# Router logits computed inside the output-product stage, weights loaded early into dead memory, row buffers cleared by GpSimd

## The chip, the cores and the metric

The kernel runs on one core of a Trainium2 chip. A core has a matrix engine (TensorE, called PE in the profile), a vector engine (VectorE, DVE), an activation engine (ScalarE, ACT), a general engine (GpSimd, POOL) and an engine that mainly starts transfers (SyncE, SP). Each runs its own instruction list in order and meets the others only at semaphores. The metric is the device time of one execution in microseconds. Less is better.

## The reference, cut to what matters

One layer of a decoder works on 512 prompt tokens and 8 sample tokens. After three token mixers it merges their outputs, multiplies by `w_o`, adds the residual and normalises. The result `h` feeds a mixture of experts:

```python
h = layer_norm(x * DN_ALPHA + merged @ w_o, ln1_g, ln1_b)
scores = sigmoid(x2d @ w_router)                  # x2d is h, 520 x 1024; w_router 1024 x 64
biased = scores + router_bias
# the best 4 of 8 groups of experts by the sum of their two best, then the best 8 experts in them
top_w = scores of the chosen, normalised, * ROUTE_SCALE
routed = sum over the chosen experts of top_w * ((silu(h @ w_gate[e]) * (h @ w_up[e])) @ w_down[e])
shared = (silu(h @ w_sh_gate) * (h @ w_sh_up)) @ w_sh_down
y = layer_norm(h * DN_ALPHA + routed + shared, ln2_g, ln2_b)
```

The products `h @ w_router` (the logits) and the three of the shared expert are what the change is about. Everything is float32.

## The kernel before, in words

The program is a row of stages, each a function that gives every engine its own list. Between two stages all engines meet: `end_phase` (line 2515) clears the stage's semaphores and lets no engine go on before all have come. Four stages matter here.

*The merge* (`phase_merge`) reads the attention outputs `g.OT`, 12 chunks of 128 partitions by 520 tokens, for the last time. *The output product* (`phase_out`, line 1653) goes over five token tiles, four of 128 tokens and one of 8. For each tile PE multiplies by `w_o` (L1692), DVE adds the residual and normalises (L1741 to L1650; ACT gives the inverse root, L1726 and L1727), PE transposes the normalised rows `g.H` (L1702) and ACT copies them from PSUM (the matrix engine's result memory, eight banks) into `g.XT` (L1721). `g.XT` is `h` with channels on partitions, which any product with `h` needs as its operand. The order on PE is written out by hand: three products, transposes of tile 0, product 3, transposes 1, product 4, transposes 2, 3 and 4. Transposes of even and odd tiles go to different pairs of banks. SP writes the rows to a scratch tensor (L1678).

*Routing* (`phase_route`, line 1757) first loads the router's weights (L1797), the shared expert's (L1799 and L1800), and then the weights of the first four experts (L1750 and L1754). PE computes all logits (L1810), then the gate and up products of the shared expert for tiles 0 and 1 (`gate_up`, L1819), then transposes the labels (L1847), and goes on with `gate_up`, ranks (L1862 to L1868) and the shared expert's down product (L1841). ACT takes the sigmoid of the logits (L1892, L1893), for which it first loads a table. DVE clears four row buffers `g.xg` (L1939), prepares small constants (L1940 to L1951), waits for the scores, and runs a long chain: it adds the bias (L1953), selects groups and experts, makes labels (L1990), waits for PE to transpose them (copy at L1997), and sorts them into lists of tokens (L2001 to L2021). GpSimd then gathers the rows of the first four experts (L1929).

*The experts* (`phase_moe`) loop over 64 experts with four sets of weight buffers.

The merge's `g.OT` and the projections `g.PT` are allocated in a scope (`mix`) that ends after the output product, so the router stage's weights lie in memory freed by it.

Of the kernel before, what the change touches and what calls it, by code (L numbers as in the profile page):

```python
# [16 lines left out]
ACT = mybir.ActivationFunctionType  # L17
AX = mybir.AxisListType

P = 128  # L20
D = 1024
KC = D // P
SEQ = 512
NB = 8
# [1628 lines left out]
def phase_out(nc, g, x):  # L1653
# [4 lines left out]
         "h_stored", "out_link", "out_act_link"))  # L1658
    s_in = [g.sem(f"out_in{i}_loaded") for i in range(4)]
    tiles = tok_tiles()  # L1660
    with ExitStack() as ctx:
        sb = lambda n, sh: ctx.enter_context(nc.sbuf_tensor("out_" + n, sh, F32))
        W, xr = g.BW, sb("x", [P, 2, D])
        gain, shift, stats, agg, rstd = sb("gain", [P, D]), sb("shift", [P, D]), sb("stats", [P, 2, 6]), sb("agg", [P, 2]), sb("rstd", [P, 1])
        block = ctx.enter_context(nc.Block())

        @block.sync
        def _(sp):
            sp.dma_start(gain[:, :], x["ln1_g"].partition_broadcast(P)).then_inc(s_in[2], 16)
            sp.dma_start(shift[:, :], x["ln1_b"].partition_broadcast(P)).then_inc(s_in[3], 16)  # L1670
            for t, (t0, m) in enumerate(tiles):
                if t >= 2:
                    sp.wait_ge(s_pre, t - 1)
                src = x["x_prompt"][0, t0:t0 + m, :] if t < NT else x["x_sample"].rearrange("b o d -> (b o) d")
                sp.dma_start(xr[0:m, t % 2, :], src).then_inc(s_in[t % 2], 16)
            for t, (t0, m) in enumerate(tiles):
                sp.wait_ge(s_h, t + 1)
                sp.dma_start(g.h_dram[t0:t0 + m, :], g.H[0:m, t, :]).then_inc(s_st, 16)  # L1678
            sp.wait_ge(s_st, 16 * 5)

        @block.tensor
        def _(pe):
# [13 lines left out]
            def transposes(t):  # L1696
                t0, m = tiles[t]
                pe.wait_ge(s_h, t + 1)
                if t >= 2:
                    pe.wait_ge(s_cp, t - 1)  # L1700
                for k in range(KC):
                    ins = nc.tensor.transpose(g.PS[:, 4 + 2 * (t % 2) + k // 4, (k % 4) * P:(k % 4) * P + m], g.H[0:m, t, k::KC],  # L1702
                                              g.ident[0:m, 0:m])
                ins.then_inc(s_tp, 1)

            for t in range(5):
                product(t)
                if t >= 2:
                    transposes(t - 2)
            transposes(3)  # L1710
            transposes(4)

        @block.scalar
        def _(act):
            link = Link(act, s_al)

            def copy_ht(t):
                t0, m = tiles[t]
                act.wait_ge(s_tp, t + 1)
                src = g.PS[:, 4 + 2 * (t % 2):6 + 2 * (t % 2), :].rearrange("p b (k m) -> p (b k) m", m=P)[:, :, 0:m]  # L1720
                nc.scalar.activation(g.XT[:, :, t0:t0 + m], src, ACT.Copy).then_inc(s_cp, 1)  # L1721
# [35 lines left out]
def phase_route(nc, g, x):  # L1757
# [4 lines left out]

    names = ("w_loaded", "init", "tok0", "logits_done", "scores_ready", "chosen", "ranks_done", "labels_ready", "labels_turned", "labels_copied",
             "over_ready", "over_t", "table_spread", "table_t", "slots_ready", "gcol_ready", "link",
             "gu_done", "sg_ready", "su_ready", "sh_ready", "ht_done", "ht_copied", "y_done", "y_copied",
             "sw_loaded", "x_zeroed")
    s = {n: g.sem("rt_" + n) for n in names}
    tiles = tok_tiles()
    with ExitStack() as ctx:
        sb = lambda n, sh, d=F32: ctx.enter_context(nc.sbuf_tensor("rt_" + n, sh, d))  # L1770
        wr = sb("wr", [P, KC, NE])
        wgu, wd = sb("wgu", [P, 2, KC, DE]), sb("wd", [P, 2, D])
        SC, BI, M, DP, T1 = (sb(n, [P, 5, NE]) for n in ("SC", "BI", "M", "DP", "T1"))
# [21 lines left out]
        @block.sync  # L1795
        def _(sp):
            sp.dma_start(wr[:, :, :], x["w_router"].rearrange("(p k) n -> p k n", k=KC)).then_inc(s["w_loaded"], 16)  # L1797
            for j, w in enumerate((x["w_sh_gate"], x["w_sh_up"])):
                sp.dma_start(wgu[:, j, :, :], w.rearrange("(p k) f -> p k f", k=KC)).then_inc(s["sw_loaded"], 16)  # L1799
            sp.dma_start(wd[:, :, :], x["w_sh_down"].rearrange("(p j) n -> p j n", j=2)).then_inc(s["sw_loaded"], 16)  # L1800
            for b in range(NW):
                expert_gate_up(sp, x, g.WG[b], slice(b, b + 1), g.s_gu[b])
                expert_down(sp, x, g.WD[b], slice(b, b + 1), g.s_d[b])

        @block.tensor
        def _(pe):
            pe.wait_ge(s["w_loaded"], 16)
            for t, (t0, m) in enumerate(tiles):
                for k in range(KC):
                    ins = nc.tensor.matmul(g.PS[0:m, 0, t * NE:(t + 1) * NE], g.XT[:, k, t0:t0 + m], wr[:, k, :],  # L1810
                                           start=k == 0, stop=k == KC - 1)
            ins.then_inc(s["logits_done"], 1)

            def gate_up(t):
# [17 lines left out]
            def down(t):  # L1832
                t0, m = tiles[t]
                pe.wait_ge(s["ht_copied"], t + 1)
                if t >= 2:
                    pe.wait_ge(s["y_copied"], t - 1)
                if t == 1:
                    pe.wait_ge(s["slots_ready"], 1)
# [31 lines left out]

            pe.wait_ge(s["sw_loaded"], 48)
            for t in range(2):
# [16 lines left out]
        def _(act):  # L1889
            act.wait_ge(s["logits_done"], 1)  # L1890
            act.wait_ge(s["init"], 1)
            nc.scalar.activation(SC[:, 0:4, :], g.PS[:, 0, 0:4 * NE].rearrange("p (t e) -> p t e", e=NE), ACT.Sigmoid).then_inc(s["scores_ready"], 1)  # L1892
            nc.scalar.activation(SC[0:NB, 4, :], g.PS[0:NB, 0, 4 * NE:5 * NE], ACT.Sigmoid).then_inc(s["scores_ready"], 1)  # L1893
            for t, (t0, m) in enumerate(tiles):
# [21 lines left out]
        def _(pool):  # L1916
# [3 lines left out]
            pool.iota(lowi[:, :, :], pattern=[[1, NG], [-1, NG]], base=0, channel_multiplier=0).then_inc(s["tok0"], 1)  # L1920
            pool.iota(toki[:, :, :], pattern=[[P * TOPK, 5], [1, TOPK]], base=0, channel_multiplier=TOPK).then_inc(s["tok0"], 1)
            pool.wait_ge(s["slots_ready"], 1)
            for u in range(NW):
# [10 lines left out]
        def _(dve):  # L1934
            link = Link(dve, s["link"])
            V = nc.vector
            dve.wait_ge(s["tok0"], 2)
            for u in range(NW):
                V.memset(g.xg[u][:, :, :], 0.0).then_inc(s["x_zeroed"], 1)  # L1939
            V.tensor_copy(g.otok[:, :, :], toki[:, :, :])  # L1940
# [565 lines left out]
def build(nc, x, y, stop=99):  # L2506
# [19 lines left out]
    with ExitStack() as ctx:  # L2526
# [16 lines left out]
        g.didx, g.otok, g.otok4, g.quarter = sb("over_index", [P, 5, TOPK], I32), sb("over_rows", [P, 5, TOPK]), sb("over_tokens", [P, 5]), sb("quarter", [P, 1])  # L2543
        g.XT = sb("XT", [P, KC, T])
        with ExitStack() as mix:
            ms = alloc(mix)
            g.OT, g.PT = ms("OT", [P, 12, T]), ms("PT", [P, NCH, T])
            with ExitStack() as att:
# [100 lines left out]
```

## Time and profile before

| what | value |
|---|---|
| median of 3 runs | 1840.32 us (1839.0 to 1842.73) |
| the profiled execution: its own time | 1840.18 us |
| its span, from the first instruction to the last | 1838.4 us |
| output product, first product to the first transfer of routing | 928.4 to 1009.4 us |
| routing, to the first transfer of the expert stage | 1009.4 to 1103.6 us |
| expert loop, first product to last | 1105.4 to 1763 us |

### The profile page before, as it was taken

Reading aid. Unit: us, or ns where it says so; the run is one execution under the profiler, and the core shown is the slowest. Engines: PE = TensorE matmul, PEld = TensorE weight load, DVE = VectorE, ACT = ScalarE, POOL = GpSimd, SP = SyncE. Lnnn points to the kernel's source line nnn. Section 1 sums busy time; section 2 is a strip of 40 time slices with the busy share of each in tenths; the row PEclk is TensorE's granted clock in tenths of the full one; section 3 lists DMA queues with packets and bytes.
Section 4 is the critical chain, followed back from the end, with each engine's and each line's share of the span. In section 5 each row is a group of like instructions: output and inputs, shape, how many; then the busy total and the mean of one; then the engine's idle time right before and its main releaser. Section 6 shows DMA issues by size and latency. Waiting matters only on the chain. (4 is left out here: it accounts for less than half of the span.)

```text
span 1838.4 us, 25350 instructions
## 1 busy us (share of the span) xinstructions
PE 1738.0 (95%) x9940; PEld 1328.1 (72%) x9940; DVE 643.9 (35%) x1091; ACT 320.3 (17%) x595; POOL 415.1 (23%) x569
## 2 busy tenths in 40 slices
PE   7999998998889999998998989999999999999958
PEld 6887774556679999887843637777777777777833
DVE  1371003446546664271333653222222222222107
ACT  0000001434532121313001011111111111111111
POOL 3010000110023332000000024544444444443200
PEclk8999998999989999999999789999999999999979
DMA  6676424002010000334221807999999999999647
GB/s 211 197 234 207 139 91 144 12 12 69 23 47 1 7 19 1 81 90 151 79 69 50 345 21 269 362 352 369 364 360 367 368 356 359 352 360 358 262 156 306
DMA packets 106893, 350.16 MB, mean 190 GB/s; under 512 B 17046, under 2 KB 38606, under 8 KB 87741
## 3 DMA queue, kind: packets, MB, share of 16 engines
q1 hardware_dynamic: 86644, 301.37, 45.1%
q0 software_dynamic: 20176, 47.80, 7.3%
q8 instruction: 49, 0.80, 0.2%
q14 instruction: 24, 0.19, 0.0%
HBM read 331.39 MB, written 34.05 MB: 199 GB/s over the span
## 5 line engine op out<-in xcount | busy, mean ns | idle before, releaser
L2204 PE MATMUL PS<-w_gu,moe_xt 128*96 128x128 f32 x2048 | 383.9, 274 | 0.0
L2203 PE MATMUL PS<-moe_xt,w_gu 128*128 128x96 f32 x1920 | 348.2, 263 | 3.9 <-DVE moe_xt L2315 3.9
L2203 PEld LDWEIGHTS PS<-moe_xt,w_gu 128*128 128x128 f32 x1920 | 291.1, 192 | 21.8 <-issue 21.8
L2204 PEld LDWEIGHTS PS<-w_gu,moe_xt 128*96 128x96 f32 x2048 | 254.8, 165 | 0.0
L352 PE MATMUL PS<-XT,in_w 128*128 128x260 f32 x1024 | 229.8, 386 | 2.0 <-PEq L2518 2.0
L2215 PE MATMUL PS<-w_d,moe_ht 128*96 128x512 f32 x512 | 230.4, 593 | 0.4 <-issue 0.4
L352 PEld LDWEIGHTS PS<-XT,in_w 128*128 128x128 f32 x1024 | 194.7, 191 | 36.2 <-issue 6.6
L2122 POOL DMA_INDIRECT rows<-scratch_h,gather_index x180 | 184.0, 1022 | 91.1 <-POOL gather_index L2115 51.5
L2215 PEld LDWEIGHTS PS<-w_d,moe_ht 128*96 128x96 f32 x512 | 78.6, 163 | 103.1 <-issue 103.1
L2321 DVE TENSOR_TENSOR moe_h<-moe_sg,PS 96x128 f32<-96x128 f32 x64 | 18.1, 283 | 349.4 <-ACT moe_sgt L2269 349.4
L2127 POOL DMA_INDIRECT scratch_expert_rows<-moe_y,moe_scol x64 | 61.0, 953 | 294.4 <-DVE moe_xt L2315 170.2
L790 PE MATMUL PS<-XT,VT 128*128 128x260 f32 x384 | 94.0, 405 | 7.5 <-DMA VT<-in_w_in 6.2
L2315 DVE STREAM_TRANSPOSE moe_xt<-rows 128x768 f32<-128x768 f32 x64 | 100.3, 1568 | 2.0 <-PEq L2518 2.0
L2272 ACT ACTIVATE moe_y<-PS 96x1024 f32<-96x1024 f32 x64 | 65.3, 1021 | 196.4 <-PE PS L2215 196.4
L790 PEld LDWEIGHTS PS<-XT,VT 128*128 128x128 f32 x384 | 77.1, 203 | 23.6 <-DMA VT<-in_w_in 6.7
L1612 PE MATMUL PS<-OT,branch_w 128*128 128x260 f32 x384 | 85.9, 387 | 4.8 <-DMA branch_w<-in_w_br_sb 4.8
L1612 PEld LDWEIGHTS PS<-OT,branch_w 128*128 128x128 f32 x384 | 74.0, 193 | 16.8 <-DMA branch_w<-in_w_br_sb 5.2
L2268 ACT ACTIVATE moe_sg<-PS 96x128 f32<-96x128 f32 x64 | 17.5, 273 | 373.9 <-PE PS L2206 373.9
L1366 POOL TENSOR_TENSOR gdn_MS<-gdn_MT,LM 128x1024 f32<-128x1024 f32 x24 | 58.8, 2453 | 89.2 <-PE PS L1157 82.9
L1692 PE MATMUL PS<-branch_w,PT 128*128 128x512 f32 (+1 forms) x160 | 70.9, 604 | 2.3 <-PEq L2518 2.3
L2318 DVE COPY moe_ht<-PS 128x96 f32<-128x96 f32 x64 | 16.5, 258 | 160.4 <-PE PS L2210 160.4
L740 POOL TENSOR_SCALAR_AFFINE_SELECT sb_sp<-sb_sp 128x128 f32<-128x128 f32 x32 | 8.2, 292 | 242.7 <-DVE sb_sp L722 242.7
(442 smaller groups left out, 2081.6 us busy)
## 6 DMA issues: line engine op xcount, KB each, us to landing
w_gu<-in_w_exp_gate SPq DMA_DIRECT2D x64, 1024.0 KB, 9.5
w_gu<-in_w_exp_up SPq DMA_DIRECT2D x64, 1024.0 KB, 12.4
w_d<-in_w_exp_down SPq DMA_DIRECT2D x64, 1024.0 KB, 6.5
in_w<-in_w_in SPq DMA_DIRECT2D x16, 1024.0 KB, 7.1
fin_row<-scratch_expert_rows SPq DMA_DIRECT2D x16, 1024.0 KB, 19.3
OT<-in_cache_sb_k SPq DMA_DIRECT2D x24, 256.0 KB, 3.6
OT<-in_cache_sb_v SPq DMA_DIRECT2D x24, 256.0 KB, 3.0
in_q_spread<-scratch_q POOLq DMA_DIRECT2D x16, 256.0 KB, 4.6
```

What stands on the lines that cost most here:

```text
L352: ins = nc.tensor.matmul(g.PS[:, 2 * c + h, 0:TH], W[n // 2 % 2][:, k, c * P:(c + 1) * P], g.XT[:, k, h * TH:(h + 1) * TH], start=k == 0, ...
L790: ins = self.nc.tensor.matmul(g.PS[:, self.bank + h, 0:TH], self.bufs[c // 2 % 2][:, k, (c % 2) * P:(c % 2 + 1) * P], g.XT[:, k, h * TH:(h ...
L1366: pool.tensor_tensor(MS[l % 2][:, :, :], MT[t % 2][:, :, :], mask_bc(g.LM[:, l + 1, :]), ALU.mult).then_inc(s["ms_ready"], 1)
L1612: ins = nc.tensor.matmul(g.PS[:, 2 * (n % 3) + h, 0:TH], W[br][:, c, j * P:(j + 1) * P], g.OT[:, 4 * br + c, h * TH:(h + 1) * TH], start=c ...
L1692: ins = nc.tensor.matmul(g.PS[0:m, 2 * (t % 2) + h, :], g.PT[:, MERGED[k], t0:t0 + m], W[k // 4][:, k % 4, h * 512:(h + 1) * 512], start=k ...
L2122: pool.indirect_dma_start(out=xg[u][:, q, :], out_offset=None, in_=h_quarters, in_offset=bass.IndirectOffsetOnAxis(ap=gcol[u][:, q:q + 1], ...
L2127: pool.indirect_dma_start(out=g.y_dram, out_offset=bass.IndirectOffsetOnAxis(ap=scol[b][0:CAP, :], axis=0), in_=yy[b][:, :], in_offset=Non ...
L2203: nc.tensor.matmul(col_major, WG[w][:, j, k, P:2 * P], xt[b][:, k, :], start=first, stop=False)
L2204: nc.tensor.matmul(row_major, xt[b][:, k, :], WG[w][:, j, k, 0:P], start=False, stop=False)
L2215: ins = nc.tensor.matmul(rows_of(b)[:, h, :], ht[b][:, j, :], WD[w][:, j, h * 512:(h + 1) * 512], start=j == 1, stop=j == 0)
L2272: return nc.scalar.activation(yy[b][:, :].rearrange("p (b n) -> p b n", b=2), rows_of(b), ACT.Copy)
L2315: return nc.vector.transpose(xt[b][:, :, :].rearrange("p k (q j) -> p q k j", j=32), xg[u][:, :, :].rearrange("p q (i k) -> p q k i", k=KC))
```

## The change

The 40 instructions for the logits move from routing into the output product's stage, between the transposes; they write bank 6. All transposes there now use banks 4 and 5, and wait for the copy of the tile before. The router's weights are loaded into a new buffer of that stage and the shared expert's into `g.OT`, which now lives as long as the kernel; SP issues these four loads after the rows of tile 1. Routing keeps no buffers for these weights (`wgu` and `wd` are now names for `g.WSG` and `g.WSD`) and no waits on them. Its sigmoid reads bank 6 and waits only for GpSimd's first fill. GpSimd instead of DVE clears the row buffers. The first down product waits for the sigmoids, since it writes bank 6.

```diff
@@ -1657,10 +1657,11 @@
     s_in = [g.sem(f"out_in{i}_loaded") for i in range(4)]
+    s_wr, s_sw = g.sem("out_router_loaded"), g.sem("out_shared_w_loaded")
     tiles = tok_tiles()
...
         sb = lambda n, sh: ctx.enter_context(nc.sbuf_tensor("out_" + n, sh, F32))
-        W, xr = g.BW, sb("x", [P, 2, D])
+        W, xr, wr = g.BW, sb("x", [P, 2, D]), sb("router", [P, KC, NE])
@@ -1673,9 +1674,15 @@
                 sp.dma_start(xr[0:m, t % 2, :], src).then_inc(s_in[t % 2], 16)
+                if t == 1:
+                    sp.dma_start(wr[:, :, :], x["w_router"].rearrange("(p k) n -> p k n", k=KC)).then_inc(s_wr, 16)
+                    for j, w in enumerate((x["w_sh_gate"], x["w_sh_up"])):
+                        sp.dma_start(g.WSG[:, j, :, :], w.rearrange("(p k) f -> p k f", k=KC)).then_inc(s_sw, 16)
+                    sp.dma_start(g.WSD, x["w_sh_down"].rearrange("(p j) n -> p j n", j=2)).then_inc(s_sw, 16)
             for t, (t0, m) in enumerate(tiles):
...
                 sp.dma_start(g.h_dram[t0:t0 + m, :], g.H[0:m, t, :]).then_inc(s_st, 16)
+            sp.wait_ge(s_sw, 48)
             sp.wait_ge(s_st, 16 * 5)
@@ -1696,19 +1703,34 @@
                 pe.wait_ge(s_h, t + 1)
-                if t >= 2:
-                    pe.wait_ge(s_cp, t - 1)
+                if t >= 1:
+                    pe.wait_ge(s_cp, t)
                 for k in range(KC):
-                    ins = nc.tensor.transpose(g.PS[:, 4 + 2 * (t % 2) + k // 4, (k % 4) * P:(k % 4) * P + m], g.H[0:m, t, k::KC],
+                    ins = nc.tensor.transpose(g.PS[:, 4 + k // 4, (k % 4) * P:(k % 4) * P + m], g.H[0:m, t, k::KC],
                                               g.ident[0:m, 0:m])
                 ins.then_inc(s_tp, 1)
+
+            def logits(t):
+
+                t0, m = tiles[t]
+                pe.wait_ge(s_cp, t + 1)
+                if t == 0:
+                    pe.wait_ge(s_wr, 16)
+                for k in range(KC):
+                    nc.tensor.matmul(g.PS[0:m, 6, t * NE:(t + 1) * NE], g.XT[:, k, t0:t0 + m], wr[:, k, :],
+                                     start=k == 0, stop=k == KC - 1)
...
                     transposes(t - 2)
+            logits(0)
+            logits(1)
             transposes(3)
+            logits(2)
+            logits(3)
             transposes(4)
+            logits(4)
@@ -1717,7 +1739,7 @@
                 act.wait_ge(s_tp, t + 1)
-                src = g.PS[:, 4 + 2 * (t % 2):6 + 2 * (t % 2), :].rearrange("p b (k m) -> p (b k) m", m=P)[:, :, 0:m]
+                src = g.PS[:, 4:6, :].rearrange("p b (k m) -> p (b k) m", m=P)[:, :, 0:m]
                 nc.scalar.activation(g.XT[:, :, t0:t0 + m], src, ACT.Copy).then_inc(s_cp, 1)
@@ -1794,23 +1815,12 @@
         def _(sp):
-            sp.dma_start(wr[:, :, :], x["w_router"].rearrange("(p k) n -> p k n", k=KC)).then_inc(s["w_loaded"], 16)
-            for j, w in enumerate((x["w_sh_gate"], x["w_sh_up"])):
-                sp.dma_start(wgu[:, j, :, :], w.rearrange("(p k) f -> p k f", k=KC)).then_inc(s["sw_loaded"], 16)
-            sp.dma_start(wd[:, :, :], x["w_sh_down"].rearrange("(p j) n -> p j n", j=2)).then_inc(s["sw_loaded"], 16)
             for b in range(NW):
...
         def _(pe):
-            pe.wait_ge(s["w_loaded"], 16)
-            for t, (t0, m) in enumerate(tiles):
-                for k in range(KC):
-                    ins = nc.tensor.matmul(g.PS[0:m, 0, t * NE:(t + 1) * NE], g.XT[:, k, t0:t0 + m], wr[:, k, :],
-                                           start=k == 0, stop=k == KC - 1)
-            ins.then_inc(s["logits_done"], 1)
-
             def gate_up(t):
@@ -1834,6 +1844,8 @@
                     pe.wait_ge(s["y_copied"], t - 1)
+                if t == 0:
+                    pe.wait_ge(s["scores_ready"], 2)
                 if t == 1:
@@ -1887,10 +1898,9 @@
         def _(act):
-            act.wait_ge(s["logits_done"], 1)
             act.wait_ge(s["init"], 1)
-            nc.scalar.activation(SC[:, 0:4, :], g.PS[:, 0, 0:4 * NE].rearrange("p (t e) -> p t e", e=NE), ACT.Sigmoid).then_inc(s["scores_ready"], 1)
-            nc.scalar.activation(SC[0:NB, 4, :], g.PS[0:NB, 0, 4 * NE:5 * NE], ACT.Sigmoid).then_inc(s["scores_ready"], 1)
+            nc.scalar.activation(SC[:, 0:4, :], g.PS[:, 6, 0:4 * NE].rearrange("p (t e) -> p t e", e=NE), ACT.Sigmoid).then_inc(s["scores_ready"], 1)
+            nc.scalar.activation(SC[0:NB, 4, :], g.PS[0:NB, 6, 4 * NE:5 * NE], ACT.Sigmoid).then_inc(s["scores_ready"], 1)
             for t, (t0, m) in enumerate(tiles):
@@ -1919,6 +1929,8 @@
             pool.iota(toki[:, :, :], pattern=[[P * TOPK, 5], [1, TOPK]], base=0, channel_multiplier=TOPK).then_inc(s["tok0"], 1)
+            for u in range(NW):
+                pool.memset(g.xg[u][:, :, :], 0.0).then_inc(s["x_zeroed"], 1)
             pool.wait_ge(s["slots_ready"], 1)
@@ -1935,8 +1947,6 @@
             dve.wait_ge(s["tok0"], 2)
-            for u in range(NW):
-                V.memset(g.xg[u][:, :, :], 0.0).then_inc(s["x_zeroed"], 1)
             V.tensor_copy(g.otok[:, :, :], toki[:, :, :])
@@ -2541,10 +2551,14 @@
-        g.XT = sb("XT", [P, KC, T])
+        g.XT, g.OT = sb("XT", [P, KC, T]), sb("OT", [P, 12, T])
+
+        shared_w = g.OT[:, :, :].rearrange("p c t -> p (c t)")
+        g.WSG = shared_w[:, 0:2 * KC * DE].rearrange("p (j k f) -> p j k f", j=2, k=KC)
+        g.WSD = shared_w[:, 2 * KC * DE:2 * KC * DE + 2 * D].rearrange("p (j n) -> p j n", j=2)
         with ExitStack() as mix:
             ms = alloc(mix)
-            g.OT, g.PT = ms("OT", [P, 12, T]), ms("PT", [P, NCH, T])
+            g.PT = ms("PT", [P, NCH, T])
             with ExitStack() as att:
```

On PE, the end of the output product and the head of routing before. `out_router` and `rt_wr` are the router's weights, `rt_wgu` the shared expert's, `ident` marks a transpose, `branch_w` holds `w_o`:

```order
L1692 MATMUL PS<-branch_w,PT 8x512 x16
L1702 MATMUL PS<-ident,PT 128x128 x16
L1702 MATMUL PS<-ident,PT 128x8 x8
L1661 UNCONDITIONAL_BRANCH
L1805 UNCONDITIONAL_BRANCH
L1810 MATMUL PS<-rt_wr,XT 128x64 x32
L1810 MATMUL PS<-rt_wr,XT 8x64 x8
L1819 MATMUL PS<-rt_wgu,XT 128x512 x16
L1847 MATMUL PS<-ident,rt_DP 64x128 x4
```

And the same place after, where the branches again mark the step from one stage to the next and `OT` holds the shared expert's weights:

```order
L1699 MATMUL PS<-branch_w,PT 8x512 x16
L1709 MATMUL PS<-ident,PT 128x128 x8
L1720 MATMUL PS<-out_router,XT 128x64 x16
L1709 MATMUL PS<-ident,PT 128x128 x8
L1720 MATMUL PS<-out_router,XT 128x64 x16
L1709 MATMUL PS<-ident,PT 128x8 x8
L1720 MATMUL PS<-out_router,XT 8x64 x8
L1662 UNCONDITIONAL_BRANCH
L1822 UNCONDITIONAL_BRANCH
L1829 MATMUL PS<-OT,XT 128x512 x16
L1859 MATMUL PS<-ident,rt_DP 64x128 x4
```

The logits of tiles 0 and 1 now stand between the transposes of tiles 2 and 3, those of tiles 2 and 3 ahead of the transposes of tile 4, and those of tile 4 end the stage.

On SP, the transfers of the two stages before:

```order
L1675 DMA out_x<-in_x_prompt 128x1024 x4
L1675 DMA out_x<-in_x_sample 8x1024
L1678 DMA scratch_h<-PT 128x1024 x4
L1678 DMA scratch_h<-PT 8x1024
L1661 UNCONDITIONAL_BRANCH
L1795 UNCONDITIONAL_BRANCH
L1797 DMA rt_wr<-in_w_router 128x512
L1799 DMA rt_wgu<-in_w_sh_gate 128x2048
L1799 DMA rt_wgu<-in_w_sh_up 128x2048
L1800 DMA rt_wd<-in_w_sh_down 128x2048
L1750 DMA w_gu<-in_w_exp_gate 128x2048
```

And after:

```order
L1676 DMA out_x<-in_x_prompt 128x1024 x2
L1678 DMA out_router<-in_w_router 128x512
L1680 DMA OT<-in_w_sh_gate 128x2048
L1680 DMA OT<-in_w_sh_up 128x2048
L1681 DMA OT<-in_w_sh_down 128x2048
L1676 DMA out_x<-in_x_prompt 128x1024 x2
L1676 DMA out_x<-in_x_sample 8x1024
L1684 DMA scratch_h<-PT 128x1024 x4
L1684 DMA scratch_h<-PT 8x1024
L1662 UNCONDITIONAL_BRANCH
L1816 UNCONDITIONAL_BRANCH
L1772 DMA w_gu<-in_w_exp_gate 128x2048
```

The four loads now stand behind the rows of tiles 0 and 1, and the experts' weights are the first transfers of routing.

## Rows read from the trace of the kernel before

**Rows 1.** The page's head: span, and busy time of the engines.

```profile
span 1838.4 us, 25350 instructions
PE 1738.0 (95%) x9940; PEld 1328.1 (72%) x9940; DVE 643.9 (35%) x1091; ACT 320.3 (17%) x595; POOL 415.1 (23%) x569
```

**Rows 2.** Timeline of PE: start, duration, line, tensors, count, idle before and releaser.

```profile
1000.77 2.05 PE L1702 MATMUL PS<-ident,PT 128*128 128x128 f32 x16
1006.86 1.04 PE L1702 MATMUL PS<-ident,PT 8*128 8x8 f32 x8 [4.03 <-DVE PT L1650]
1012.09 15.72 PE L1810 MATMUL PS<-rt_wr,XT 128*128 128x64 f32 x80 [4.18 <-DMA rt_wr<-in_w_router]
1027.73 15.58 PE L1819 MATMUL PS<-rt_wgu,XT 128*128 128x512 f32 x32
1043.15 0.72 PE L1847 MATMUL PS<-ident,rt_DP 128*64 128x128 f32 x5
```

**Rows 3.** Timeline of DVE, head of routing.

```profile
1010.49 3.12 DVE L1939 MEMSET rows<- 128x768 f32 x4 [3.69 <-POOL rt_toki L1921]
...
1014.69 0.20 DVE L1951 TENSOR_SCALAR rt_low<-rt_low 128x64 f32<-128x64 f32 x1
1028.43 0.49 DVE L1953 TENSOR_TENSOR rt_BI<-rt_SC,rb_bc 128x320 f32<-128x320 f32 x1 [13.54 <-ACT rt_SC L1893]
...
1039.83 0.49 DVE L1990 TENSOR_TENSOR rt_DP<-rt_T,rt_M 128x320 f32<-128x320 f32 x1
...
1043.98 0.69 DVE L1997 COPY rt_AB<-PS 64x520 f32<-64x520 f32 x1 [1.78 <-PE PS L1847]
```

**Rows 4.** Timeline of ACT around the step from one stage to the next.

```profile
1007.94 0.22 ACT L1721 ACTIVATE XT<-PS 128x64 f32<-128x64 f32 x1 [2.85 <-PE PS L1702]
1009.65 1.28 ACT L1892 ACT_TABLE_LOAD   x1 [1.49 <-POOL rt_one L1918]
1027.84 0.38 ACT L1892 ACTIVATE rt_SC<-PS 128x256 f32<-128x256 f32 x1 [16.91 <-PE PS L1810]
1028.12 0.20 ACT L1893 ACTIVATE rt_SC<-PS 8x64 f32<-8x64 f32 x1
```

**Rows 5.** Timeline of SP's transfers there; SPq is its queue.

```profile
973.15 33.97 SPq L1678 DMA_DIRECT2D scratch_h<-PT  x5
1009.40 0.34 SPq L1797 DMA_DIRECT2D rt_wr<-in_w_router  x1
```

**Rows 6.** Waits of SP: us in total, times, longest.

```profile
SPq L1661 <- DMA scratch_h<-PT: 1.5, 1, 1.5
```

**Rows 7.** Timeline of POOL, a fill at the head of routing.

```profile
1009.59 0.36 POOL L1919 MEMSET rt_sht<- 128x320 f32 x1
```

**Rows 8.** Groups by line and shape in routing: busy us, mean ns, idle before.

```profile
L1810 PE MATMUL PS<-rt_wr,XT 128*128 128x64 f32 x64 | 13.9, 422 | 4.2 <-DMA rt_wr<-in_w_router 4.2
...
L1810 PE MATMUL PS<-rt_wr,XT 128*8 128x64 f32 x16 | 1.9, 312 | 0.0
```

**Rows 9.** Windows: length, busy of PE, PEld, DVE, ACT, POOL, then clock, DMA share, GB/s.

```profile
928.00:944.30 16.30, 15.92 (x33) 6.97 (x34) 0.03 (x1) 1.28 (x1) 0.00 (x0) 0.90 0.39 130
1012.00:1027.70 15.70, 15.62 (x80) 15.32 (x80) 2.57 (x15) 0.00 (x0) 0.00 (x0) 0.50 1.01 421
1027.70:1030.90 3.20, 3.20 (x5) 1.52 (x5) 2.44 (x30) 1.76 (x3) 0.00 (x0) 0.50 1.01 421
1057.90:1063.20 5.30, 0.00 (x0) 0.00 (x0) 5.03 (x12) 0.60 (x2) 0.00 (x0) 0.86 0.00 0
1063.80:1068.40 4.60, 4.60 (x7) 0.78 (x7) 1.79 (x7) 0.00 (x0) 2.03 (x5) 0.50 0.00 0
1073.10:1078.80 5.70, 5.70 (x41) 5.09 (x40) 0.41 (x1) 0.64 (x2) 4.30 (x5) 0.99 0.27 76
1078.90:1085.50 6.60, 6.55 (x12) 3.00 (x12) 5.74 (x24) 0.77 (x2) 3.01 (x3) 0.50 0.09 24
1105.40:1765.00 659.60, 656.64 (x4672) 518.37 (x4672) 144.51 (x260) 91.65 (x192) 274.09 (x367) 1.00 0.90 340
```

More of the change, by code:

```diff
@@ L1757, in phase_route @@
 def phase_route(nc, g, x):
-    names = ("w_loaded", "init", "tok0", "logits_done", "scores_ready", "chosen", "ranks_done", "labels_ready", "labels_turned", "labels_copied",
+    names = ("init", "tok0", "scores_ready", "chosen", "ranks_done", "labels_ready", "labels_turned", "labels_copied",
              "over_ready", "over_t", "table_spread", "table_t", "slots_ready", "gcol_ready", "link",
              "gu_done", "sg_ready", "su_ready", "sh_ready", "ht_done", "ht_copied", "y_done", "y_copied",
-             "sw_loaded", "x_zeroed")
+             "x_zeroed")
     s = {n: g.sem("rt_" + n) for n in names}
@@ L1770, in phase_route @@
         sb = lambda n, sh, d=F32: ctx.enter_context(nc.sbuf_tensor("rt_" + n, sh, d))
-        wr = sb("wr", [P, KC, NE])
-        wgu, wd = sb("wgu", [P, 2, KC, DE]), sb("wd", [P, 2, D])
+        wgu, wd = g.WSG, g.WSD
         SC, BI, M, DP, T1 = (sb(n, [P, 5, NE]) for n in ("SC", "BI", "M", "DP", "T1"))
@@ L1869, in ranks @@
                 ins.then_inc(s["ranks_done"], 1)
-            pe.wait_ge(s["sw_loaded"], 48)
             for t in range(2):
```

## The prediction

> **What bounds the kernel now.** The page's head comes first: PE is busy for 1738.0 of 1838.4 us [rows 1]. That is an average over stages, so I read the two stages around the change on the timelines of PE, DVE, ACT and SP, and then the granted clock by windows.
>
> The output product ends with a copy at 1008.16 (1007.94 + 0.22) [rows 4]. SP's last store of rows was issued by 1007.12 (973.15 + 33.97) [rows 5], and SP waits 1.5 us for it [rows 6], until 1008.62. Routing's first transfer starts at 1009.40 [rows 5], so the step between stages costs 0.78. I call this start S; before it is 1009.40.
>
> In routing PE stands still until the router's weights land at 1012.09 and spends 15.72 us on logits [rows 2]. The two sigmoids follow at 1027.84 and 1028.12 [rows 4], and DVE, which had been idle for 13.54, adds the bias at 1028.43 [rows 3]. From there two things run side by side. DVE needs 11.89 us to the labels (1028.43 to 1039.83 + 0.49) [rows 3]. PE needs 15.42 for the shared expert's first two tiles (1027.73 to 1043.15) and only then transposes the labels [rows 2]; DVE waits 1.78 for that [rows 3]. So 33.75 us (1009.40 to 1043.15) lie between the start of routing and the labels' transposes, all on the path. Behind them DVE's sorting leads: from 1057.9 to 1063.2 PE and the DMA engines are both idle [rows 9]. The expert loop, 659.60 us with PE busy for 656.64 [rows 9], starts only after the stage has ended, so a shift of the labels reaches the end of the kernel.
>
> **The output product gets longer.** PE is free of product 4 at 1000.77, where 16 transposes take 2.05 [rows 2], 1.02 per tile. Then it stood idle for 4.03 until the last tile's rows came [rows 2]. The new list puts 80 logit matmuls (two per instruction) into this stretch. Their price has two ends. At the lower clock 64 of them took 13.9 us, 0.217 each, and the 16 of the small tile 1.9 [rows 8], at 0.50 throughout [rows 9]. At the upper clock the nearest row is the ranks' stretch, also mostly 128x64: 41 in 5.70 us, 0.139 each [rows 9].
>
> Which clock holds? PE enters the logits from dense products. The ranks entered at the upper clock as well, held it for 5.7 us and left it at their end; the 6.60 us behind them ran at 0.50 [rows 9]. And 15.7 us of logits never raised it, though PE was busy for 15.62 [rows 9]. I therefore take tiles 0 and 1 at the upper price and the rest at the lower. The sum, with times of this execution:
> - transposes 2: 1000.77 + 1.02 = 1001.8
> - logits 0 and 1: 32 x 0.139 = 4.45, to 1006.25 (their copies are long done)
> - transposes 3, between 1.02 and twice that, 1.5: 1007.75
> - logits 2 and 3: 32 x 0.217 = 6.95, to 1014.7 (tile 3's copy runs beside tile 2)
> - transposes 4: 1.04 [rows 2], their copy 0.26 with its handoff [rows 4], logits 4: 1.9, to 1017.9
> - the step: 0.78. S is 1018.7, 9.3 later than before. The store of rows keeps its place and is covered.
>
> Bounds: all at the upper price (the small tile at half) S is 1014.75, 5.35 later; all at the lower one 1021.7, 12.3 later.
>
> The Trainium skill's page "TensorE: Matmul & The Clock Gate", section "What's actually happening", says that the throttled clock is the default and activity releases it. Read as busy time, that would keep the logits at the upper clock; the row of logits, busy yet at 0.50, speaks against it, and the first rival prices it.
>
> **Routing's head gets shorter.** The wait for weights and the logits are gone from PE; `gate_up` starts at S. Before, it took 15.42 with the clock low for the first 3.20 [rows 2, 9]. Other low stretches at such a start were 4.60 and 6.60 [rows 9]; each low microsecond loses half. With 4.6 it is 16.1, with 6.6 it is 17.1, and with none 15.42 - 1.6 = 13.8.
>
> DVE: before, it starts at 1010.49, S + 1.09, when GpSimd's first five instructions are done. Four fills of 3.12 go away; the small constants (1013.61 to 1014.89) take 1.28 [rows 3]. DVE is ready at S + 2.4. ACT loads its table from about S + 0.25, 1.28, then 0.6 for both sigmoids [rows 4]: S + 2.1. This load lay under the logits before and is now uncovered, but still ahead of DVE. Labels: S + 2.4 + 11.9 = S + 14.3. So PE is last again, at S + 16.1, and the head shrinks from 33.75 to 16.1, by 17.65.
>
> **Loads.** The four loads (3.25 MB) are issued behind the rows of tiles 0 and 1, soon after the stage's start at 928.4. The stretch from there used 0.39 of the DMA engines in 16.3 us [rows 9], so about 10 us are free against some 8 at the 421 GB/s of the logits' window [rows 9]. They land by about 944, over 55 us before PE asks for them; were they late, PE would wait at 1001.8 and pay one for one. SP waits after them for DVE's first tile anyway. The experts' loads start 8 us later than before (they were behind these four) but no longer queue; before, all was still by 1057.9 [rows 9] and the loop starts at 1105. Nothing gained or lost.
>
> **Fills on GpSimd.** One of 320 elements took 0.36 [rows 7]; 768 cost 0.87, the four 3.5, done by S + 4.4; the gathers that need them wait for lists that DVE finishes some 20 us behind the labels (1043.15 to 1063.2). The trace shows no fill beside DVE's constants. Bounds: 0, and DVE pushed back by all 3.5, labels at S + 17.8, 1.7 behind PE. I take 0. The wait before the first down product and the shared banks for transposes cost nothing: sigmoids and copies are over by then.
>
> The Trainium skill's page "SBUF — State Buffer", section "Who interferes with whom", says that copies, casts and scalar operations of DVE can use a port pair shared with GpSimd, and that whoever comes second waits for the other's whole instruction. No run here shows it. The constants are of that kind; the second rival is this mechanism.
>
> **Sum.** 9.3 - 17.65 = -8.35 us. The profiled execution took 1840.18, so 1831.8. It lies 0.14 under the median of the runs, which changes nothing.
>
> **Rivals.**
> 1. The clock stays up from product 4 into routing. For it: PE has hardly a gap. Against it: the ranks and the logits [rows 9]. S is 5.35 later, `gate_up` takes 13.8, and DVE's S + 14.3 decides: 5.35 + 14.3 - 33.75 = -14.1, 1826.1.
> 2. DVE's constants wait for the fills: labels at S + 17.8. Net 9.3 + 17.8 - 33.75 = -6.65, 1833.5.
> 3. The clock is low from the first logit and for 6.6 us of `gate_up`: 12.3 + 17.1 - 33.75 = -4.35, 1835.8. Low stretches further on (4.60 and 6.60 before [rows 9]) may add or spare 1 to 2 us. Nothing excludes it; it needs a fall within a microsecond of the transposes.
> 4. Slower: the expert loop's buffers lie elsewhere, since `g.OT` now stays allocated, and the loop loses its pace. It is 64 rounds of 10.3 us, DMA at 0.90 [rows 9]. Break-even is 8.35 / 64 = 0.13 us per round; 2% of the loop costs 13.2 and gives 1845. Against it: its instructions and transfers are the same.
> That the change doesn't do what it says would be logits still waited for inside routing; the instruction lists exclude it.
>
> **How the numbers follow.** Chances: forecast 0.62 (its own range 1829 to 1834.5, from the clock's fall a few us earlier or later), rival 1 0.12, rival 2 0.10, rival 3 0.10, rival 4 0.06. A difference under 0.2%, 3.7 us, counts as none. Faster: the forecast, rivals 1 and 2 and half of rival 3, 0.89. Same: the other half and a little of rival 4, 0.06. Slower: 0.05. The range of 1827.5 to 1837 leaves out most of rivals 1 and 4.
>
> **What would show it.** PE goes from transposes 2 to logits without a gap; S lies 9 us later, and the clock falls between 1005 and 1009 in the old times. The last logits end the stage, not the store. In routing PE starts with `gate_up` at S, DVE adds the bias near S + 2.5, and the labels' transposes start near S + 16, with DVE waiting about 2 us for them. All later rows move by one amount. I am wrong if S moves by more than 12.3 or less than 5.35, if DVE is later than PE at the labels, or if a round of the expert loop changes by 0.1 us.

## The result, and the profile after

The changed kernel takes 1827.55 us (median of 4 runs, 1824.85 to 1828.99), the kernel before 1839.83 beside it: ratio 0.9929, interval 0.9912 to 0.9946. The medians differ by 12.3 us, the ratio stands for 13.1, and 8.35 was forecast. The time lies at the lower edge of the range of 1827.5 to 1837, and the ratio applied to the 1840.32 that the range was set against gives 1827.3, just under it. One execution in the table of experiments, of e7_enter_low, took 2993.81 us at a mean granted clock of 0.552; why is not known, and its ratio leaves it out.

The page's head, and the first transfers of the output product, routing and expert stages on SP's timeline (start, duration, line, out<-in):

```profile
span 1823.0 us, 25353 instructions
...
PE 1727.8 (95%) x9940; PEld 1319.1 (72%) x9940; DVE 642.5 (35%) x1087; ACT 320.6 (18%) x595; POOL 417.8 (23%) x573
```

```profile
926.14 0.35 SPq L1670 DMA_DIRECT2D out_gain<-in_ln_g  x1
...
1011.71 0.33 SPq L1772 DMA_DIRECT2D w_gu<-in_w_exp_gate  x1
...
1088.22 0.38 SPq L2101 DMA_DIRECT2D XT<-scratch_h  x1
```

Two of these starts in the kernel before (the third is in [rows 5]):

```profile
928.18 0.35 SPq L1669 DMA_DIRECT2D out_gain<-in_ln_g  x1
...
1103.64 0.38 SPq L2091 DMA_DIRECT2D XT<-scratch_h  x1
```

With the copy of the labels on DVE between them (1043.98 in [rows 3], 1029.50 below) the spans divide so:

| stretch | before | after | change | forecast |
|---|---|---|---|---|
| all before the output product's stage | 928.18 | 926.14 | -2.04 | 0 |
| that stage, to routing's start S | 81.22 | 85.57 | +4.35 | +9.3 |
| S to the labels' copy | 34.58 | 17.79 | -16.79 | -17.65 |
| copy to the expert stage | 59.66 | 58.72 | -0.94 | 0 |
| the rest | 734.76 | 734.78 | +0.02 | 0 |

The first line holds no changed instruction; over this run and all those below it lies between 926.14 and 930.94, so its 2.04 is scatter. The middle three give -13.4, near the 12.3 of the medians and the 13.1 of the ratio.

PE from the transposes of tile 2 to the labels, then its clock in stretches of that (columns: us, PE busy and matmuls, PEclk, DMA share, GB/s), against [rows 2, 9]:

```profile
998.74 1.16 PE L1709 MATMUL PS<-ident,PT 128*128 128x128 f32 x8
999.74 3.68 PE L1720 MATMUL PS<-out_router,XT 128*128 128x64 f32 x32
1003.26 1.09 PE L1709 MATMUL PS<-ident,PT 128*128 128x128 f32 x8
1004.19 3.68 PE L1720 MATMUL PS<-out_router,XT 128*128 128x64 f32 x32
1007.80 1.04 PE L1709 MATMUL PS<-ident,PT 8*128 8x8 f32 x8
1009.16 1.88 PE L1720 MATMUL PS<-out_router,XT 128*8 128x64 f32 x16 [0.31 <-ACT XT L1743]
1011.76 15.82 PE L1829 MATMUL PS<-OT,XT 128*128 128x512 f32 x32 [0.72 <-PEq L2528]
1027.64 0.75 PE L1859 MATMUL PS<-ident,rt_DP 128*64 128x128 f32 x5
```

```profile
999.80:1003.20 3.40, 3.40 (x33) 1.00 0.00 0
1004.20:1007.80 3.60, 3.60 (x34) 1.00 0.06 9
1007.80:1011.00 3.20, 2.89 (x25) 0.63 0.00 0
...
1011.76:1016.00 4.24, 4.24 (x6) 0.56 0.77 263
```

In finer steps, where the clock falls:

```profile
1008.39:1008.64 0.25, 0.25 (x5) 1.00 0.00 0
1008.64:1008.89 0.25, 0.21 (x2) 0.54 0.00 0
```

All 64 logits of the full tiles run at the upper level, 32 in some 3.6 us, 0.113 each. The clock falls only in the small tile's part, at the end of its transposes (1007.80 to 1008.84).

DVE in routing's head, and GpSimd's fills:

```profile
1012.60 1.36 DVE L1950 CAST over_rows<-rt_toki 128x40 f32<-128x40 int32 x1 [7.83 <-POOL rt_toki L1931]
1012.70 1.26 DVE L1951 CAST rt_ip<-iota_p 128x1 f32<-128x1 int32 x1
1012.76 1.20 DVE L1952 TENSOR_SCALAR rt_qi<-iota_p 128x1 int32<-128x1 int32 x1
1014.01 0.15 DVE L1953 CAST quarter<-rt_qi 128x1 f32<-128x1 int32 x1
1014.08 0.60 DVE L1954 CAST rt_ie<-iota_e 128x64 f32<-128x64 int32 x1
...
1014.76 0.66 DVE L1960 CAST rt_low<-rt_lowi 128x64 f32<-128x64 int32 x1
...
1015.69 0.49 DVE L1963 TENSOR_TENSOR rt_BI<-rt_SC,rb_bc 128x320 f32<-128x320 f32 x1
...
1027.10 0.49 DVE L2000 TENSOR_TENSOR rt_DP<-rt_T,rt_M 128x320 f32<-128x320 f32 x1
...
1028.98 0.49 DVE L2005 TENSOR_TENSOR rt_SC<-rt_SC,rt_den 128x320 f32<-128x320 f32 x1
1029.50 0.69 DVE L2007 COPY rt_AB<-PS 64x520 f32<-64x520 f32 x1
```

```profile
1012.51 2.86 POOL L1933 MEMSET rows<- 128x768 f32 x4
```

The bias (L1963) starts at S + 3.98, not S + 2.4. PE's transposes are done at 1028.39, yet the copy starts at 1029.50 with no wait marked: DVE is at rows of its own chain until 1029.47 (L2005). Before, DVE waited 1.78 for PE there [rows 3].

### The profile page after: what moved, and what is told of

It reads as the page before. It is cut to its first block and busy times, and to the rows that moved or that the text cites. A ratio compares the mean times of both kernels' runs of the same rounds, so it can differ in the third digit from the quotient of the medians.

```text
span 1823.0 us, 25353 instructions
## 1 busy us (share of the span) xinstructions
PE 1727.8 (95%) x9940; PEld 1319.1 (72%) x9940; DVE 642.5 (35%) x1087; ACT 320.6 (18%) x595; POOL 417.8 (23%) x573
```

## The experiments

Ratios are against the kernel before, with the interval. The column S is the start of routing counted from the output product's first transfer; bias and copy on DVE count from S. The two runs with one execution have no ratio and are used for their traces alone.

| run | median us (runs) | ratio | S | bias | labels' copy |
|---|---|---|---|---|---|
| after_again | 1826.69 (5) | 0.9925 [0.9912, 0.9939] | 85.56 | 3.98 | 17.79 |
| e1_loads_only | 1837.81 (11) | 0.9981 [0.9972, 0.9990] | 81.32 | 16.36 | 31.58 |
| e2_back_to_back | 1828.11 (5) | 0.9931 [0.9917, 0.9945] | 86.24 | 3.97 | 17.78 |
| e3_fills_late | 1824.63 (5) | 0.9905 [0.9892, 0.9919] | 85.59 | 2.35 | 16.51 |
| e4_fills_on_dve | 1828.80 (5) | 0.9923 [0.9910, 0.9936] | 85.60 | 5.51 | 19.32 |
| e5_dense_first | 1842.42 (1) | | 81.34 | 25.06 | 38.87 |
| e6_gate_up_first | 1822.03 (5) | 0.9882 [0.9867, 0.9898] | 85.56 | 2.35 | 16.54 |
| e7_enter_low | 1837.74 (10) | 0.9981 [0.9971, 0.9991] | 96.08 | 3.97 | 17.79 |
| e8_twice | 1834.13 (1) | | 93.35 | 3.98 | 17.79 |
| e9_ranks_between | 1818.21 (4) | 0.9875 [0.9854, 0.9895] | 85.56 | 2.36 | 16.53 |

**after_again**: the changed kernel once more, no edit.

> The changed kernel once more, unaltered. Its first profile had routing start 85.6 us behind the output product (81.2 before), with the clock at its upper level through the logits of tiles 0 to 3 and a fall only behind the transposes of tile 4. Theory A (the transposes that stand between the logits keep the clock up): the fall comes again after tile 3's logits, and routing starts 85 to 86 us behind the output product. Theory B (the moment of the fall varies from execution to execution, and the first profile was a lucky one): the fall lies elsewhere, as early as the logits of tile 1, and routing starts up to 90. Both: 11 to 13 us faster than before.

Every stretch of the table above agrees within 0.1 us but the scattering first one, and the clock falls some 82.5 us behind the stage's start as in the first profile. Nothing here speaks for theory B.

**e1_loads_only**: the loads stay early (but for the down weights, which come last in routing), the logits go back to the head of routing, and the sigmoids wait for them again.

```diff
-            logits(0)
-            logits(1)
             transposes(3)
-            logits(2)
-            logits(3)
             transposes(4)
-            logits(4)
...
         def _(pe):
+            for t, (t0, m) in enumerate(tiles):
+                for k in range(KC):
+                    ins = nc.tensor.matmul(g.PS[0:m, 6, t * NE:(t + 1) * NE], g.XT[:, k, t0:t0 + m], g.WR[:, k, :],
```

> The weights of router and shared gate and up products are loaded early, but the logits stay in routing (the down weights are loaded last in routing). Both theories: routing starts 81.2 us behind the output product as before; its logits run at 0.50 throughout and take 15.4 us from the start of routing; labels are transposed 31 us behind that start (33.75 before, 15.9 in the changed kernel). So 2.5 us faster than before and some 10 us slower than the changed kernel: the gain is the logits' place, not the wait for their weights.

```profile
1009.75 15.69 PE L1813 MATMUL PS<-OT,XT 128*128 128x64 f32 x80 [1.64 <-PEq L2523]
```

```profile
1009.80:1025.30 15.50, 15.50 (x80) 0.50 0.95 379
```

With the logits in routing the change is worth some 3.5 us (0.19%); the copy comes 3.0 us earlier than before. The fills stay on GpSimd here, but DVE waits 12.42 us for the scores anyway. The logits cost what they cost before, at 0.50.

**e2_back_to_back**: no transposes among the logits of the full tiles.

```diff
-            logits(0)
-            logits(1)
             transposes(3)
-            logits(2)
-            logits(3)
+            for t in range(4):
+                logits(t)
             transposes(4)
```

> The changed kernel with tile 3's transposes ahead of all logits, so that the logits of tiles 0 to 3 run back to back. Theory A: without transposes between them the clock falls within these 64 matmuls, the rest costs 0.217 instead of 0.115 us each, and routing starts 1 to 3 us later than in the changed kernel (86.5 to 89 us behind the output product). Theory B: the order makes no difference, the same spread as in the changed kernel.

```profile
1004.84 7.26 PE L1720 MATMUL PS<-out_router,XT 128*128 128x64 f32 x64
1012.03 1.04 PE L1709 MATMUL PS<-ident,PT 8*128 8x8 f32 x8
1013.38 1.06 PE L1720 MATMUL PS<-out_router,XT 128*8 128x64 f32 x16 [0.31 <-ACT XT L1741]
```

```profile
1004.90:1012.00 7.10, 7.10 (x65) 1.00 0.03 5
```

Without a break 64 logits take 7.26 us at 1.00 throughout, and the small tile's 16 take 1.06 where they took 1.88 in the changed kernel. Theory A falls: the transposes between them are not what holds the level, and the logits don't lose it within their row. S is 0.7 later all the same, since PE waits 1.20 for the copy of tile 2 ahead of tile 3's transposes.

**e3_fills_late**: GpSimd clears the row buffers only once the labels are ready.

```diff
+            pool.wait_ge(s["labels_ready"], 1)
             for u in range(NW):
                 pool.memset(g.xg[u][:, :, :], 0.0).then_inc(s["x_zeroed"], 1)
```

> The changed kernel with GpSimd's four fills held back until DVE has made the labels. In the changed kernel DVE's small constants took 3.1 us instead of 1.3 and single casts up to 1.36 instead of 0.12, beside the fills. If the fills did it (port lock): constants in 1.3, bias added 2.5 us behind the start of routing (4.0 in the changed kernel), copy of the labels at 16.8 instead of 17.8, about 1 us gained, since PE's labels at 15.9 are then last. If something else of the stage's start did it: constants still 3 us, nothing gained.

DVE at the same places as above:

```profile
1014.90 0.18 DVE L1951 CAST over_rows<-rt_toki 128x40 f32<-128x40 int32 x1 [7.85 <-POOL rt_toki L1931]
1015.00 0.15 DVE L1952 CAST rt_ip<-iota_p 128x1 f32<-128x1 int32 x1
1015.06 0.14 DVE L1953 TENSOR_SCALAR rt_qi<-iota_p 128x1 int32<-128x1 int32 x1
...
1016.36 0.49 DVE L1964 TENSOR_TENSOR rt_BI<-rt_SC,rb_bc 128x320 f32<-128x320 f32 x1
```

The constants shrink from 1.36, 1.26 and 1.20 to 0.18, 0.15 and 0.14, and the copy comes 1.28 us earlier. So the fills had held DVE up. Behind the copy another 1.0 us is gained (57.71 to the expert stage, not 58.72), where PE's rows are the same and took other times; this is not put down to the fills. The intervals of this run and of after_again overlap; the gain is read from the trace.

**e4_fills_on_dve**: the four fills back on DVE, ahead of its constants, as before the change.

```diff
-            for u in range(NW):
-                pool.memset(g.xg[u][:, :, :], 0.0).then_inc(s["x_zeroed"], 1)
...
             dve.wait_ge(s["tok0"], 2)
+            for u in range(NW):
+                V.memset(g.xg[u][:, :, :], 0.0).then_inc(s["x_zeroed"], 1)
```

> The changed kernel with the four fills on DVE again, ahead of its constants. If the fills cost their own time on whichever engine holds DVE up: DVE starts 1.1 us behind routing's start, fills 2.9, constants 1.3, so the bias is added at 5.2 (4.0 in the changed kernel, 2.35 with the fills held back), the labels are ready at 17.1, their copy at 19.0: 1.2 us slower than the changed kernel. If PE still decided at the labels (15.9 + 0.8), it would be no slower.

The copy comes 1.53 us later than in the changed kernel (expected 1.2) and 2.81 later than in e3. So of the 2.81 us that the fills cost on DVE (3.12 us of rows), the move to GpSimd wins 1.53 and gives 1.28 back in DVE's waits.

**e5_dense_first**: as e1, but the logits stand behind the first two `gate_up` in routing, so PE comes to them at the upper level while the experts' weights load.

```diff
             for t in range(2):
                 gate_up(t)
+            for t, (t0, m) in enumerate(tiles):
+                for k in range(KC):
+                    ins = nc.tensor.matmul(g.PS[0:m, 6, t * NE:(t + 1) * NE], g.XT[:, k, t0:t0 + m], g.WR[:, k, :],
```

> As the kernel with early loads and the logits in routing, but with PE doing the shared expert's products of tiles 0 and 1 first and the logits behind them. Theory C (the logits of full tiles keep the level of the clock at which PE enters them): they are entered at the upper level and take 0.115 us each, 64 in 7.4, beside the experts' loads. Theory D (the low price is one of routing, where 420 GB/s of loads run beside): 0.217 again, 13.9 in all. Slower than before by 2 to 8 us either way, since DVE gets its scores later.

```profile
1026.08 8.24 PE L1875 MATMUL PS<-OT,XT 128*128 128x64 f32 x80
```

```profile
1026.10:1034.20 8.10, 8.10 (x81) 1.00 1.02 418
```

All 80 take 8.24 us at 1.00 beside 418 GB/s, against 15.69 at 0.50 in e1. Theory D falls: the loads beside them don't set the price. The kernel as a whole gains nothing: the scores come late, the labels' copy at S + 38.87, and its one execution (1842.42) lies within the spread of the kernel before.

**e7_enter_low**: all logits stay in the output product's stage, but behind the small tile's transposes.

```diff
-            logits(0)
-            logits(1)
             transposes(3)
-            logits(2)
-            logits(3)
             transposes(4)
-            logits(4)
+            for t in range(5):
+                logits(t)
```

> The changed kernel with the transposes of tiles 3 and 4 ahead of all logits: PE waits about 2.5 us for the last tile's rows, then runs all 80 logit matmuls. In the kernel before, the clock fell at those last transposes. Theory C: entered at the lower level, the logits cost 0.217 each and stay there though nothing is loaded beside them: 15.4 us, routing starts 96 to 97 us behind the output product, 9 to 11 us slower than the changed kernel. Theory D (loads beside them made the low price): 0.115, routing starts near 89, 3 us slower.

```profile
1007.05 1.04 PE L1709 MATMUL PS<-ident,PT 8*128 8x8 f32 x8 [2.60 <-DVE PT L1650]
1008.02 15.72 PE L1720 MATMUL PS<-out_router,XT 128*128 128x64 f32 x80
```

```profile
1008.10:1023.70 15.60, 15.60 (x80) 0.50 0.01 1
```

PE waits 2.60 us, and within the small transposes behind that the clock falls (0.96 from 1007.34 to 1007.59, then 0.50). So PE comes to the logits at the lower level, and the same instructions in the same stage, with the DMA engines idle, take 15.72 us. S is 10.5 us later than in the changed kernel and the gain shrinks to that of e1. Theory C holds for these chains: the level at which PE comes to the logits decides.

**e8_twice**: as e2, the logits of the full tiles issued twice over.

```diff
-            for t in range(4):
+            for t in (0, 1, 2, 3, 0, 1, 2, 3):
                 logits(t)
```

> The third tile first and then the logits of the four full tiles, as in the run with the logits back to back, but these 64 multiplications are issued twice over: 128 in a row, each start writing the same bank again, so the result is the same. Theory C (a level that these multiplications enter they keep): all 128 go at 0.113 us at clock 1.00, 14.5 us in all, and routing's first transfer comes 7.3 us later than in that run, 93.5 us behind the stage's first transfer. The rival (the level is lost underway, as it was after 5.7 us of the ranks in the kernel before): the multiplications after some point behind 7.26 us take 0.217 each and the clock falls inside the row; if it falls at 9 us, 48 of them cost 0.104 more, 5 us, and routing starts at about 98.5.

```profile
1004.25 14.40 PE L1720 MATMUL PS<-out_router,XT 128*128 128x64 f32 x128
1018.58 1.04 PE L1709 MATMUL PS<-ident,PT 8*128 8x8 f32 x8
1019.93 1.06 PE L1720 MATMUL PS<-out_router,XT 128*8 128x64 f32 x16 [0.31 <-ACT XT L1741]
1021.72 13.97 PE L1827 MATMUL PS<-OT,XT 128*128 128x512 f32 x32 [0.72 <-PEq L2526]
```

```profile
1004.30:1018.50 14.20, 14.20 (x129) 1.00 0.02 3
```

128 take 14.40 us, 0.1125 each, at 1.00 to the end; S is 93.35 (expected 93.5). The level isn't lost on the way, nor behind it: the small tile's rows take 1.04 and 1.06 us, and `gate_up` takes 13.97 where it took 15.82 in the changed kernel.

**e6_gate_up_first** and **e9_ranks_between** look for a better version. Both have the late fills. In e6 `gate_up` of the small tile covers PE's wait for the table; in e9 the ranks move between `gate_up` products.

```diff
-            table()
             gate_up(4)
+            table()
             ranks()
```

```diff
-            for t in range(2, 4):
-                gate_up(t)
-            table()
-            gate_up(4)
+            gate_up(2)
             ranks()
+            gate_up(3)
+            gate_up(4)
+            table()
```

> The changed kernel with the fills held back and the shared expert's last product (tile 4) ahead of the table's transposes, in the 6.4 us in which PE stands idle for DVE's sorting. PE's 8.9 us of that product then lie beside the sorting: table up to 1 us later, ranks 7 to 8 us earlier, routing's end 7 us earlier than with the fills held back alone. If the gathers or DVE's chain behind the ranks (19 us) end last instead, 3 to 5 us. So 1816 to 1821 us.

> Fills after the labels, as in the run with the late fills; TensorE's order is now gate_up of the third tile, the ranks, gate_up of the fourth and of the small tile, the table, and then the down products. In the run with gate_up of the small tile ahead of the table the ranks stood behind all of gate_up, and the clock was 0.75 in them and 0.56 in the first down product after them. If the ranks no longer stand next to the first down product, that one takes about 3.6 us instead of 6.3 and the expert stage begins nearer: 1817 to 1820 us. The rival: VectorE's chain behind the ranks or the gathers end last whatever TensorE's order is: the same as that run within 1 us, 1821 to 1823. Where the ranks come so early that TensorE waits for the labels' copy, the table comes later and nothing is gained.

Windows over the ranks and what follows them, first e6, then e9 (its last row is the first down product):

```profile
1054.20:1061.60 7.40, 7.40 (x41) 0.75 0.13 39
1061.70:1068.90 7.20, 7.15 (x13) 0.56 0.23 65
```

```profile
1037.50:1044.30 6.80, 6.80 (x41) 0.81 1.02 419
1044.30:1052.00 7.70, 7.70 (x14) 0.72 0.22 87
...
1062.20:1066.00 3.80, 3.71 (x10) 1.00 0.01 2
```

e6 fills the wait: from S to the expert stage it takes 69.30 us (16.54 + 52.76), the changed kernel 76.51 (17.79 + 58.72), and the intervals of the two don't overlap. The fair neighbour is e3, which has the late fills too: it takes 74.22 (16.51 + 57.71), so `gate_up` in the wait is worth 4.9 us in the trace, while the intervals of e3 and e6 overlap. The forecast of 1816 to 1821 was missed by 1 us. The ranks start 8.1 us earlier behind S than in e3, as expected, but 3.2 of that is lost again, since the ranks take 7.53 us and the first down product 6.12 (5.90 and 4.56 in e3): the clock, not DVE's chain.

In e9 the first down product is at 1.00, as expected, but `gate_up` behind the ranks is now the one at 0.72: the low stretch moved along with the ranks. PE is done 50.3 us behind the labels' copy (51.1 in e6), so of the expected 3 us it wins 0.7. The table now comes late, too: DVE has it ready at 1049.86 and, two rows later, stands idle for 10.41 us until PE has turned it, and the last row of DVE's chain behind that ends the stage, 0.4 us behind the last row of ACT:

```profile
1082.11 0.20 DVE L2065 CAST over<-PS 1x64 int32<-1x64 f32 x1
```

From the labels' copy to the expert stage it takes 52.65 us, as in e6, which the rival had said; its condition, that DVE's chain ends last, came true in e9 but not in e6. The intervals of the two overlap, so they can't be told apart, and that the median lies in the forecast's 1817 to 1820 is luck.

## Why the prediction was right in sign and missed the size

- **The price of the logits: the step that failed.** The prediction took tiles 0 and 1 at 0.139 us and tiles 2 and 3 at 0.217, "busy yet at 0.50" being read as a property of these instructions. The runs show no such property. Entered at the upper level they stay there at 0.113 (changed kernel, e2, e5, e8); entered at the lower they stay there too (e1, e7). From first start to the next row's start the logits of full tiles took 3.52 and 3.61 us instead of 4.45 and 6.95, 4.27 less, and the transposes of tile 3 took 0.93 instead of 1.5. That is 4.84 of the 4.95 by which S came ahead of the forecast.
- **The lower bound was too high.** 0.139 came from the ranks' row at 0.99, a mix of several operands, and these logits are cheaper at the same level. S came 4.35 later, under the bound of 5.35, which the prediction had named as a sign of being wrong.
- **The first rival's condition came true for the full tiles only.** The clock then fell in the small tile's part, and `gate_up` took 15.82, near the forecast's 16.1 from S. So PE's labels came at S + 15.93, as forecast. That the time lies near the first rival's 1826.1 is in part luck: its S was 1.0 too late, its head too short.
- **The second rival's mechanism was real, and was priced at nothing.** Without the fills beside it (e3) DVE has the labels at S + 14.25 and PE turns them at S + 15.68: the forecast's S + 14.3 and S + 16.1. With them DVE is 1.6 us late at the bias, has the labels at S + 15.88, and is last at the copy, which costs 1.28. That DVE might be later than PE was the prediction's other sign of being wrong that came.
- **How DVE was held up.** The Trainium skill's page "SBUF — State Buffer", section "Who interferes with whom", says that casts and scalar operations of DVE can contend with GpSimd for a shared pair of ports, and that whoever comes second waits for the other's whole instruction. The trace agrees in the main: the four fills of the changed kernel end at 1013.25, 1013.92, 1014.64 and 1015.38, and the held-up rows end 0.04 to 0.06 us behind the second, third and fourth (1013.96, then 1014.68 to 1014.70, then 1015.42). But the first three rows start during the first fill and wait through two, and the cast of 128x1 at L1953 took 0.15 beside the third, so which rows are held and which only stand behind a held one is not shown.
- **Right:** the loads were covered, `gate_up` started at S (0.05 behind it) at a low clock, and the rest from the expert stage on was unchanged (734.76 and 734.78), which ends the fourth rival. The 0.86 lost in the head and the 0.94 won behind the copy nearly cancel, which is luck. Of the 0.94, 0.56 lies in `gate_up` of the small tile, the ranks and the first down product, the same rows with other times; 0.39 lies in the step behind the last row (1.14 before, 0.75 after) and is not explained.
- **On the clock** the Trainium skill's page "TensorE: Matmul & The Clock Gate", section "What's actually happening", says that the throttled state is the default and activity releases it. PE was fully busy in both e7's window and e8's, one at 0.50 and the other at 1.00, so busy time alone doesn't give the level here, and the measurement decides.

**Open:** why the ranks, also mostly 128x64, lose the level (0.75 and 0.81 over their stretch in e6 and e9) while 128 logits hold it; and what made the clock fall in the changed kernel. It fell there at the end of the small transposes, ahead of the wait for their copy and of the 8-token logits, so these two didn't bring it down. The same three ran at 1.00 in e2 and e8; in e2 the clock fell only behind them, while PE stood idle between the stages, and in e8 it didn't fall at all. So none of them brings the fall by itself, and what sets its moment was not tried.

## What to carry to other kernels

Price a short matmul by the clock level at which TensorE comes to it, not by the level at which its row was seen: the same 80 matmuls took 8.24 us behind dense products and 15.7 behind a wait. So try small products right behind dense ones, ahead of any wait, and look at the clock in the trace: the ranks stood behind dense products too (e6, e9) and lost the level. Work handed to GpSimd wasn't free for VectorE when both ran at once; look for a place where VectorE has no casts or scalar operations to do.

## What the runs showed that was not expected

The chain of logits, float32 matmuls of 128x64, neither raised the clock nor let it fall: 15.72 us at 0.50 in e7, 14.40 us at 1.00 in e8. The ranks, mostly of the same shape, did let it fall. And beside four memsets by GpSimd, two casts and a scalar operation of VectorE went from 0.14 to 0.18 us to 1.20 to 1.36.
